# A hybrid decoder block on eight cores: close of the RWKV mixer and tail in one block, attention by halves, key norms as a column per head

## The edit

The close of the mixer and the tail become one block: each engine goes from one to the other with no barrier. The weights of `out` are rounded and split (in place in the ring's slots) in `finish`. The second half of the memory's value columns is made by eight `wide` products of 512 columns (four in the last chunk, `finish` included, and four in the tail) instead of eight pieces in the last chunk and the close. In the tail the norm, q's turns, the scores, the softmax, the values and `wo` go by halves, the FFN's first group alternates units of gate and up, and the last down product ends half by half. The tail's ring opens its further slots one by one, and has eight in the end. From the third chunk on the key norms are made as one column per head: eight columns are squared-summed, rooted and inverted, copied out to 64 columns a head, and transposed back by TensorE into PSUM; the close does the same with the variances. ScalarE makes the decays' exponents ahead of the last level of merges, VectorE makes the keys a step sooner, and the products of a constant that nothing reads (`k.idle`) are gone from the chunks, the close and the tail.

```diff
+    def wide_product(self, pe, n):
+        part, m = divmod(n, 2)
+        pe.wait_ge(self.by_dve, done_by(MEM_DVE, f"wide_lo{min(part, 2)}"))
+        w_hi, w_lo = self.wide_rooms(min(part, 2))
+        own = slice(m * P, (m + 1) * P)
+        for i in range(2):
+            kt = 2 * part + i
+            w = 2 * (part - 2) + i if part >= 2 else i
+            for step, (h, weights) in enumerate(((self.h_hi, w_hi), (self.h_lo, w_hi), (self.h_hi, w_lo))):
+                ins = self.nc.tensor.matmul(self.bank[:, 6 + m, :], h[:, kt, own], weights[:, w, :],
+                                            start=(kt == 0 and step == 0), stop=(kt == KD - 1 and step == 2))
+        ins.then_inc(self.by_pe, 1)
...
@@ -1660,8 +1716,21 @@
             self.act_prep(c - 1, "keep_k")
         if c == len(EARLY):
             pe.wait_ge(t.v_kept, len(EARLY))
-        mm(bank[:, norm_bank(c), :], k.const["pair_ones"], t.t1[:, :, :].rearrange("p f t -> p (f t)"), start=True,
-           stop=True).then_inc(t.prep_pe, 1)
+        if c in EARLY:
+            mm(bank[:, norm_bank(c), :], k.const["pair_ones"], t.t1[:, :, :].rearrange("p f t -> p (f t)"), start=True,
+               stop=True).then_inc(t.prep_pe, 1)
+            return
+        for f in range(RT):
+            ins = mm(bank[:, norm_bank(c), 2 * f:2 * f + 2], t.t1[:, f, :], k.const["pair_ones"][:, 0:P:RN], start=True, stop=True)
+        ins.then_inc(t.prep_pe, 1)
+    def spread_norms(self, c):
+        nc, k, t = self.nc, self.k, self.t
+        self.dve_prep(c, "rate_bias")
+        for f in range(RT):
+            ins = nc.tensor.transpose(t.bank[:, 7, f * P:(f + 1) * P], t.norm_rows[:, f, :], k.const["ident"])
+        ins.then_inc(t.prep_pe, 1)
 
     def gates(self, c):
         nc, pe, k, t, bank, mm = self.nc, self.pe, self.k, self.t, self.t.bank, self.nc.tensor.matmul
...
+        if c not in EARLY:
+            self.dve_prep(c, "kk")
         for f in range(RT):
             ins = mm(bank[:, 6 + f // 2, (f % 2) * CUM:(f % 2 + 1) * CUM], t.sig_w[:, f * P:(f + 1) * P],
...
+        mm(bank[:, 0, :], const["pair_ones"], flat2(t.y[:, :, :]), start=True, stop=True).then_inc(t.close_pe, 1)
+        gla_rows.product(pe, bank[:, 4, :], 0, (2, 3))
         pe.wait_ge(t.close_act, at(CLOSE_ACT, "centred_sq", c))
-        mm(bank[:, 7, :], const["pair_ones"], flat2(t.ysq[:, :, :]), start=True, stop=True).then_inc(t.close_pe, 1)
-        gla_rows.product(pe, bank[:, 4, :], 0, (3,))
-        gla_rows.product(pe, bank[:, 5, :], 1, range(4))
-        for e in range(2):
-            memory.product(pe, LAST, 1, e)
-        for _ in range(4):
-            mm(bank[:, 0, :], const["ident"], k.idle, start=True, stop=True)
+        for f in range(RT):
+            ins = mm(bank[:, 2, 2 * f:2 * f + 2], t.ysq[:, f, :], const["pair_ones"][:, 0:P:RN], start=True, stop=True)
+        ins.then_inc(t.close_pe, 1)
+        gla_rows.product(pe, bank[:, 5, :], 1, (0, 1))
+        pe.wait_ge(t.close_dve, at(CLOSE_DVE, "inv_rows", c))
+        for f in range(RT):
+            ins = nc.tensor.transpose(bank[:, 3, f * P:(f + 1) * P], t.inv_rows[:, f, :], const["ident"])
+        ins.then_inc(t.close_pe, 1)
...
-                if c:
+                if c == LAST:
+                    keys.act_prep(c, "keep_k")
+                    memory.wide_product(pe, 0)
+                elif c:
...
             pe.wait_ge(t.fin_dve, at(FIN_DVE, "state_sum", prev))
-        if c:
+        if 0 < c < LAST:
             memory.product(pe, c - 1, 1, 1)
         if nxt is not None:
             keys.bonus(nxt)
         chunk_h(c)
-        if c and nxt is not None:
-            mm(bank[:, 1, :], const["ident"], k.idle, start=True, stop=True)
         if c == 0:
             memory.norm_tensor(pe, 1)
...
         keep_u(c)
-        memory.keep(act, LAST, 0)
+        gla_rows.round(act, 1)
+        tail.open_roots(act)
+        for n in range(2):
+            tail.round_out(act, n)
         act.wait_ge(t.fin_pe, at(FIN_PE, "outputs", c))
         copy(t.y[:, :, :], t.flat(1)).then_inc(t.fin_act, 1)
 
     def close(c):
         act.wait_ge(t.close_dve, at(CLOSE_DVE, "centred", c))
         fn(t.ysq[:, :, :], t.y[:, :, :], ACT.Square).then_inc(t.close_act, 1)
-        memory.keep(act, LAST, 1)
-        memory.round_w(act, LAST, 1)
         act.wait_ge(t.close_pe, at(CLOSE_PE, "variances", c))
-        fn(t.yroot[:, :, :], t.flat(7), ACT.Sqrt, scale=1.0 / RN, bias=k.eps[:, 2:3]).then_inc(t.close_act, 1)
+        fn(t.yroot, bank[:, 2, 0:RH], ACT.Sqrt, scale=1.0 / RN, bias=k.eps[:, 2:3]).then_inc(t.close_act, 1)
+        memory.wide_round(act, 2)
+        act.wait_ge(t.close_dve, at(CLOSE_DVE, "written", c))
+        tail.round_mix(act)
...
+            if lv == LEVELS[-1] and nxt is not None:
+                keys.decays(nxt)
             for n, g in enumerate("ab"):
...
@@ -2132,8 +2223,6 @@
                 if c >= 2:
                     act.wait_ge(t.fin_pe, at(FIN_PE, "removed", c - 2))
                 copy(t.px[c % 2][HALVES[1], :, :], t.p[c % HELD][HALVES[1], :, :]).then_inc(t.core_act, 1)
-                if nxt is not None:
-                    keys.decays(nxt)
         if nxt is not None:
             keys.bonus(nxt)
             keys.keep_keys(nxt)
...
+        if c not in EARLY:
+            self.done(nc.vector.tensor_scalar(t.norm_roots, t.norm_roots, 1e-12, None, ALU.max))
+            self.own(c, "root_max")
+            self.done(recip(t.norm_inv, t.norm_roots))
+            return
         self.done(nc.vector.tensor_scalar(t.t2[:, :, :], t.t2[:, :, :], 1e-12, None, ALU.max))
         self.own(c, "root_max")
         self.done(recip(t.t2[:, 0:RT // 2, :], t.t2[:, 0:RT // 2, :]))
@@ -2230,13 +2324,22 @@
     def norms(self, c):
         nc, dve, k, t, bank, par, tt = self.nc, self.dve, self.k, self.t, self.t.bank, self.k.par, self.nc.vector.tensor_tensor
         stt, recip = nc.vector.scalar_tensor_tensor, nc.vector.reciprocal
-        self.done(recip(t.t2[:, RT // 2:RT, :], t.t2[:, RT // 2:RT, :]))
+        if c in EARLY:
+            self.done(recip(t.t2[:, RT // 2:RT, :], t.t2[:, RT // 2:RT, :]))
+            return
+        self.own(c, "inv_norm0")
+        self.done(nc.vector.tensor_copy(t.norm_rows[:, :, :].rearrange("p f t -> p (f t)").rearrange("p (h i) -> p h i", i=RN),
+                                        wide(t.norm_inv, RN)))
 
     def unit_keys(self, c):
         nc, dve, k, t, bank, par, tt = self.nc, self.dve, self.k, self.t, self.t.bank, self.k.par, self.nc.vector.tensor_tensor
         stt, recip = nc.vector.scalar_tensor_tensor, nc.vector.reciprocal
-        self.own(c, "inv_norm1")
-        self.done(tt(t.kk[:, :, :], t.kk[:, :, :], t.t2[:, :, :], ALU.mult))
+        if c in EARLY:
+            self.own(c, "inv_norm1")
+            self.done(tt(t.kk[:, :, :], t.kk[:, :, :], t.t2[:, :, :], ALU.mult))
+        else:
+            dve.wait_ge(t.prep_pe, at(PREP_PE, "norms_spread", c))
+            self.done(tt(t.kk[:, :, :], t.kk[:, :, :], t.flat(7), ALU.mult))
 
...
         own_close("centred")
         dve.wait_ge(t.close_act, at(CLOSE_ACT, "centred_sq", c))
         tt(y, y, t.gates[:, :, :], ALU.mult).then_inc(t.close_dve, 1)
-        memory.rest_w(dve, LAST, 1)
         dve.wait_ge(t.close_act, at(CLOSE_ACT, "roots", c))
-        recip(t.yroot[:, :, :], t.yroot[:, :, :]).then_inc(t.close_dve, 1)
+        recip(t.yinv, t.yroot).then_inc(t.close_dve, 1)
         own_close("inv_std")
-        tt(y, y, t.yroot[:, :, :], ALU.mult).then_inc(t.close_dve, 1)
+        nc.vector.tensor_copy(t.inv_rows[:, :, :].rearrange("p f t -> p (f t)").rearrange("p (h i) -> p h i", i=RN),
+                              wide(t.yinv, RN)).then_inc(t.close_dve, 1)
+        dve.wait_ge(t.close_pe, at(CLOSE_PE, "spread", c))
+        tt(y, y, t.flat(3), ALU.mult).then_inc(t.close_dve, 1)
         own_close("normed")
         tt(t.r, y, t.bonus[:, :, :], ALU.add).then_inc(t.close_dve, 1)
-        for e in range(2):
-            memory.add(dve, LAST, e)
+        tail.rest_mix(dve)
+        dve.wait_ge(gla_rows.by_pe, 1)
...
-        if nxt is not None:
+            keys.norms(nxt)
             keys.biases(nxt)
         for lv, width in enumerate(MERGES):
             if 0 < lv < LEVELS[-1]:
...
             def _(pe):
                 rwkv_tensor(nc, pe, k, t, memory, gla_rows)
+                tail.tensor(pe)
 
             @block.scalar
             def _(act):
-                rwkv_scalar(nc, act, k, t, memory, gla_rows)
+                rwkv_scalar(nc, act, k, t, memory, gla_rows, tail)
+                act.wait_ge(gla_rows.by_pe, GLA_UNITS)
+                tail.scalar(act)
 
             @block.gpsimd
...
+MORE = 2
+LATE = 2
+LATE_SLOTS = FIRST + 10
+SPLIT = 3
...
+    def rest_out(self, dve, n):
+        dve.wait_ge(self.by_act, done_by(TAIL_ACT, f"out_hi{n}"))
+        self.nc.vector.tensor_tensor(self.ring.split_in_place(OUT_UNIT + n, HALF), self.ring.unit(dve, OUT_UNIT + n, HALF),
```

(145 more changed lines are left out.)

897 lines of the change are left out of this document (473 added, 424 removed).

## The program it belongs to

```python
def rwkv7_mixer(z, mu, w0, w2, a0, a2, g2, k_k, k_a, r_k, ln_g, ln_b):
    ...
    kk = (k * k_k).reshape(B, T, H, N)
    kk = kk / jnp.maximum(jnp.sqrt(jnp.sum(kk * kk, axis=-1, keepdims=True)), 1e-12)
    k = k * (1.0 + (a - 1.0) * k_a)
    ...
    y = rwkv7_scan(r_h, w_h, k_h, v_h, -kk, kk * a_h)
    mean = jnp.mean(y, axis=-1, keepdims=True)
    var = jnp.mean(jnp.square(y - mean), axis=-1, keepdims=True)
    y = (y - mean) * lax.rsqrt(var + RWKV_LN_EPS) * ln_g.reshape(H, N) + ln_b.reshape(H, N)
    bonus = jnp.sum(r_h * k_h * r_k, axis=-1, keepdims=True) * v_h
    y = (y + bonus).reshape(B, T, RWKV_WIDTH) * g.astype(f32)
    ...
def memory_cross_attention(h, mem_n, wq, wkv, wo):
    ...
    q = (h @ wq).reshape(B, T, MEM_HEADS, MEM_HEAD_DIM)
    k, v = jnp.split(mem_n @ wkv, 2, axis=-1)
    ...
    s = jnp.einsum('bthd,bmhd->bhtm', q, k).astype(jnp.float32) * (MEM_HEAD_DIM ** -0.5)
    p = jax.nn.softmax(s, axis=-1).astype(v.dtype)
    o = jnp.einsum('bhtm,bmhd->bthd', p, v).reshape(B, T, D_MODEL)
    return o @ wo

def swiglu_ffn(h, w_gate_up, w_down):
    gate, up = jnp.split(h @ w_gate_up, 2, axis=-1)
    return (jax.nn.silu(gate) * up) @ w_down

def hybrid_layer(x, mem, ...):
    z = rms_norm(x, norm_mix_g) @ w_in
    ...
    x = x + jnp.concatenate([o_gla, o_rwkv], axis=-1) @ w_out
    x = x + memory_cross_attention(rms_norm(x, norm_mem_x_g), rms_norm(mem, norm_mem_g), wq_mem, wkv_mem, wo_mem)
    x = x + swiglu_ffn(rms_norm(x, norm_ffn_g), w_gate_up, w_down)
    return x
```

## The kernel as it stood

| what | value |
|---|---|
| time of the two runs | 674.64 us and 700.86 us, median 687.75 us |
| the profiled execution, time | 673.16 us |
| its span, slowest core | 671.4 us (the eight cores: 659.9 to 671.4 us) |
| granted TensorE clock, that core | 0.968 |
| PE, DVE, ACT busy over the span | 92%, 67%, 53% |
| 300 to 420 us (chunks), PE / DVE / ACT busy | 117.3 / 95.2 / 75.0 us of 120 us |
| 490 to 520 us (close, barrier, out), PE busy | 24.6 of 30 us, clock 0.94 |
| 520 to 550 us (q, attention), PE busy | 25.2 of 30 us, clock 0.94 |
| 580 to 671 us (FFN), PE / DVE / ACT busy | 82.0 / 73.4 / 59.7 of 91 us, DMA 79% |

### Profiler output for the unedited kernel

The page is one execution under the profiler, slowest core; times in us unless marked ns, Lnnn a source line. Parts: engine busy times, 40 slices in busy tenths (PEclk is TensorE's granted clock), DMA queues, the critical chain, the costliest instruction groups (busy, mean ns, idle before and its releaser), DMA issues. The chain is left out here.

```text
span 671.4 us, 14805 instructions; the slowest of 8 cores (659.9 to 671.4 us)
## 1 busy us (share of the span) xinstructions
PE 617.1 (92%) x6362; PEld 524.3 (78%) x6362; DVE 447.5 (67%) x588; ACT 356.9 (53%) x513; POOL 119.3 (18%) x275
## 2 busy tenths in 40 slices
PE   5989999999999968899999999899997888999994
PEld 4978798988887847697888879798864666888883
DVE  4454664346695858668788787853758636898883
ACT  5446643234634466556575665532527436877772
POOL 1320000000000716340725345242000000000000
PEclk9999999999999979689999999999998989999998
DMA  8503340115021027100031004003249947799980
GB/s 247 178 1 98 107 129 29 32 31 157 32 82 50 5 76 256 18 10 11 10 120 26 11 10 136 10 10 135 65 136 283 343 178 250 221 316 341 346 281 31
DMA packets 35122, 80.66 MB, mean 120 GB/s; under 512 B 19905, under 2 KB 21106, under 8 KB 28274
## 3 DMA queue, kind: packets, MB, share of 16 engines
q1 hardware_dynamic: 35058, 79.72, 37.7%
HBM read 78.14 MB, written 1.57 MB: 119 GB/s over the span
## 5 line engine op out<-in xcount | busy, mean ns | idle before, releaser
L2853 DVE TENSOR_TENSOR tail_w_lo<-ring,tail_w_hi 128x2048 fp32r<-128x2048 f32 x43 | 97.7, 2289 | 20.3 <-ACT tail_w_hi L2771 20.2
L2771 ACT CAST tail_w_hi<-ring 128x2048 fp32r<-128x2048 f32 x43 | 81.8, 1913 | 24.8 <-PE banks L2651 15.5
L2162 POOL TENSOR_TENSOR shared<-shared 64x14 f32<-64x14 f32 (+6 forms) x112 | 38.2, 341 | 297.7 <-DMA shared<-raw_blocks 289.6
L653 PE MATMUL banks<-proj_h_hi,proj_w_hi 128*128 128x512 f32 (+1 forms) x184 | 68.4, 372 | 0.0
L653 PE MATMUL banks<-proj_h_lo,proj_w_hi 128*128 128x512 f32 (+1 forms) x184 | 67.2, 365 | 0.0
L653 PE MATMUL banks<-proj_h_hi,proj_w_lo 128*128 128x512 f32 (+1 forms) x184 | 67.2, 365 | 0.0
L718 ACT CAST proj_w_hi<-proj_w 128x512 fp32r<-128x512 f32 x52 | 29.6, 619 | 62.0 <-PE banks L653 38.2
L2648 PE MATMUL banks<-tail_w_hi,tail_a_hi 128*128 128x512 f32 (+1 forms) x120 | 46.2, 390 | 5.8 <-DVE tail_a_lo L2858 2.9
L2648 PE MATMUL banks<-tail_w_hi,tail_a_lo 128*128 128x512 f32 (+1 forms) x120 | 45.2, 382 | 0.0
L936 DVE TENSOR_TENSOR proj_w_lo<-proj_w,proj_w_hi 128x512 fp32r<-128x512 f32 x48 | 33.3, 735 | 15.8 <-ACT proj_w_hi L718 15.7
L653 PEld LDWEIGHTS banks<-proj_h_hi,proj_w_hi 128*128 128x128 f32 x184 | 34.8, 189 | 5.9 <-issue 0.6
(11 more groups left out here) (432 smaller groups left out, 1671.9 us busy)
## 6 DMA issues: line engine op xcount, KB each, us to landing
ring<-in_units SPq DMA_DIRECT2D x53, 1024.0 KB, 12.2
proj_w<-in_w_in SPq DMA_DIRECT2D x14, 512.0 KB, 4.1
proj_w<-in_w_in SPq DMA_DIRECT2D x24, 256.0 KB, 4.5
z_rwkv<-in_x SPq DMA_DIRECT2D x8, 512.0 KB, 10.1
mem_rows_tok<-in_mem SPq DMA_DIRECT2D x2, 512.0 KB, 8.4
consts<-in_consts SPq DMA_DIRECT2D x1, 514.0 KB, 11.7
raw_blocks<-consts SPq DMA_DIRECT2D x8, 64.0 KB, 2.2
shared<-raw_blocks SPq DMA_DIRECT2D x8, 64.0 KB, 2.2
```

Source lines behind the costliest of these rows:

```text
L653: mm = nc.tensor.matmul(bank[:, u, h, 0:width], a[:, kt, :], b[:, kt, cols], start=(kt == 0 and m == 0), stop=(kt == KD - 1 and m == 2))
L2162: tt(product, y[:, above, j:j + 1].to_broadcast(shape), y[:, j:j + 1, after].to_broadcast(shape), ALU.mult).then_inc(t.solving, 1)
L2771: copy(w_hi[:, (n - first_unit) % SPLIT, :], raw[:, 0, :]).then_inc(w_rounded, 1)
L2853: tt(w_lo[:, u, :], ring.unit(dve, n, UNIT)[:, 0, :], w_hi[:, u, :].bitcast(F32), ALU.subtract).then_inc(w_split, 1)
```

## Timing with the edit

The edit saved 3.3% of the run time.

The changed kernel took 653.92 us in the median of 11 runs, the kernel before 679.47 us in the median of 10 runs on the same chip. The ratio of the two is 0.9666, with a 95% interval of 0.9618 to 0.9714: 3.3% faster, some 22 us. The profiled execution took 651.61 us. (Both medians contain runs in which some cores had a lower clock; the ratio leaves them out.)

A forecast was written before the change was run, and what follows sets the result against it. It took TensorE to bound the chunks, and a serial chain over TensorE, ScalarE and VectorE the close to gate. 3 + 1.7 + 3.4 - 2 + 6.5 + 5.5 + 5.5 + 1.5 = 25 us, from 673 to 648 us; range 637 to 662 us.

The forecast's parts named there:

- The barrier and out: Close to q: ScalarE's idle until 503.15 us goes, 3.4 us; out with split weights and half a norm, 6.5 us less.
- The close: Reciprocal of 3.35 us becomes a tiny one and a copy, 1.7 us less; out's weight work before y's copy, perhaps 2 us more.
- q and attention: End of q to wo's start, 19.1 us: by halves, with two wide products of 1.4 us as filling, 13.5 us, 5.5 us less.
- wo to gate: From wo's end to gate, 551.01 to 568.46 us with 10.9 us of products: 5.5 of the 6.5 us idle go.
- The end: At the kernel's end, the last half product and norm give 1.5 us.
- The chunks: Smaller reciprocals in six of eight chunks: VectorE gains some 2.5 us a chunk, TensorE 0.5 us, 3 us in all.
- the ring: Shorter middle leaves it less time to fill, FFN waits on transfers, transposes add 1.5 us a chunk: end at 668 us.

## Afterwards

### Why the prediction was right in its sum, and where its terms were off

**The main cause.** The kernel became 3.3% faster (653.92 us against 679.47 us in the medians, ratio 0.9666, 0.9618 to 0.9714) because waits, many of them filled with products that nothing reads, went out of the serial chain from the close of the mixer to the FFN's first group. In the slowest cores of the two profiles the stages from the last chunk's copy of w to the FFN's first turn are shorter by 2.6, 6.0, 8.3 and 2.8 us, 19.8 us of the 21.6 us between the spans. In them TensorE stood still for 14.0 us before and 6.9 us after, and 12.9 us of unread products became none, while its other work took 79 us in both. That the changes inside the chunks (norms, keys, exponents, unread product) had no part in it was shown by undoing them under the new close and tail: that kernel took 649.70 us, 0.960 of the kernel before (0.948 to 0.972), no slower than the whole change. Within the 19.8 us, runs show 4.7 to 6.0 us for the single block (what putting two back costs) and 1.6 us for the interleaving of the attention's halves; how the rest divides is read from the traces and wasn't tried piece by piece.

**The sum.** Forecast were 25 us; measured were about 22 us. It came out near in part by luck, because misses in both directions cancelled: attention won more than forecast, wo to gate and the end less, and the chunks nothing. In the two profiles chance helped too, as the stage ahead of the chunks, which the change doesn't touch, was 5.0 us shorter.

**The barrier and out: 3.4 and 6.5 us forecast.** Before, ScalarE rounded the mix at 503.15 us, 3.4 us after it was written; after, it does so 0.03 us later. From rounding to q it was 16.1 us and is 10.0 us. Both sizes hold, but the barrier's had another reason than the one given. These rows of the kernel before (start, length, what) show the centring of y, and then what the block waited for:

```profile
490.14 0.69 DVE L2324 SCALAR_TENSOR_TENSOR shared<-banks,shared 128x512 f32<-128x512 f32 x1 [2.92 <-PE banks L1841]
...
499.04 0.69 DVE L2334 TENSOR_TENSOR z_r<-shared,z_rwkv 128x512 f32<-128x512 f32 x1
499.28 3.59 PE L1851 MATMUL banks<-consts 128*128 128x512 f32 x8
499.65 0.74 DVE L1376 TENSOR_TENSOR mem_v_tok<-mem_v_tok,banks 128x256 f32<-128x256 f32 x2
```

TensorE's last work in the block were the close's four unread products (eight instructions, to 502.87 us), and in all eight cores ScalarE began 0.27 to 0.28 us after they ended; the row of its wait of 8.26 us, too, names TensorE's queue (PEq) as what ended it. VectorE was done at 500.39 us. So by these rows some 2.5 of the 3.4 us are these products and not the barrier; a kernel that drops them and keeps the barrier wasn't run. With two blocks put back in the changed kernel and nothing else, the stretch from rounding to q grew to 14.7 to 16.0 us, so having no barrier is worth 4.7 to 6.0 us in the changed kernel, and not only its wait: ScalarE stood still for 3.2 us until VectorE had subtracted a unit, and TensorE's next twelve products took 4.6 us instead of 2.8 us at the lower clock that followed. The Trainium skill, "TensorE: Matmul & The Clock Gate", section "HAM oscillation — how this bites in real kernels", says that waits of TensorE make the products after them cold; in this place the trace agrees.

**The close: a gain of 1.7 us and a loss of 2 us forecast.** Measured from the last copy of w to the rounding of the mix are 2.6 us less, and the wait between the mix's writing and its rounding fell by 3.4 us; so the close itself got 0.8 us longer, against 0.3 us forecast. Both of its terms were larger than forecast: from the last copy of w to the centring of y it took 10.9 us (479.23 to 490.14 us) and takes 14.2 us (478.12 to 492.30 us), and from there to the written mix 9.6 us and now 7.1 us. The reciprocal of 3.35 us did become one of 0.20 us and a copy of 0.43 us, and the multiply then waited 2.2 us for TensorE's transposes, which stand behind six useful products of the GLA mixer's rows (494.75 to 497.10 us) in TensorE's order. The copy of y came at 489.55 us, behind two casts of 1.9 us and a table load of 1.28 us, and the centring at 492.30 us, behind two subtractions of 2.3 us. That this order is what costs it is read from the rows and wasn't tried.

**q and attention: 5.5 us forecast, 8.3 us measured.** The term was too small, for a reason other than the one given. With the attention in one piece again the stretch was 25.1 us and not 23.5 us: the interleaving by halves is worth 1.6 us, where the forecast had it carry the term together with the two wide products. By the traces the 8.3 us are made up so: TensorE's idle time fell by 4.6 us, five unread products of 4.3 us gave way to two wide ones of 2.8 us, and the remaining 2.2 us are the same products at a higher clock; the 1.6 us lie somewhere among these. From the start of q to the start of wo its waits were 5.4 us before and are 0.7 us after, in these rows of the waits of each kernel (what waited for what: us in total, times, longest):

```profile
PE banks L2661 <- DVE tail_e L2898: 2.4, 1, 2.4
PE banks L2661 <- DVE tail_q L2888: 1.6, 1, 1.6
...
PE banks L2688 <- DVE tail_qT L2890: 0.9, 1, 0.9
PE banks L2648 <- DVE tail_o_lo L2858: 0.5, 1, 0.5
```

```profile
PE banks L2888 <- ACT tail_pT L3032: 0.7, 1, 0.7
```

q goes through ScalarE and no longer waits behind a subtraction of a weight unit on VectorE, and the softmax, 4.9 us between scores and turn before, has useful products under it. The granted clock from the start of q to the start of wo was 0.95 before and is 1.00 after. Neither the new order on VectorE nor the place of the wide products was put back alone.

**wo to gate: 5.5 us forecast, 2.8 us measured.** This step failed: it took for granted that the second norm hides under products. It doesn't. VectorE adds the first half at 541.48 us, then subtracts a weight unit for 2.28 us, and only then makes the gain; the gate starts at 546.40 us, 5.0 us after the last product of wo's first half and 1.8 us after that of its second, and it waits again for the unit split at 549.60 to 551.88 us. From wo's start to gate's start the kernel took 17.5 us and takes 13.5 us, 4.0 us less; from there to the FFN's first turn, 1.2 us of it are lost again. TensorE's waiting time in the stage was 5.2 us, 2.6 us idle and 2.6 us filled with three unread products, and is 2.1 us, all idle. The order is the program's: on VectorE the unit's split stands ahead of the gain.

**The end: 1.5 us forecast, 0.5 us measured.** The last turn to the end took 12.8 us and takes 12.2 us.

**The chunks: 3 us forecast, nothing measured.** A chunk did get 0.7 us shorter, 29.7 to 29.0 us, where 0.5 us a chunk was forecast. All of that is the product that nothing reads: put back, it made the period 29.9 us, and with full norms and two long reciprocals but without it the period was mostly 28.8 to 29.1 us. So the norms as columns, which took some 2.5 us a chunk from VectorE, gave TensorE nothing, as the bound was TensorE's. At full clock the whole walk over the chunks gained more than was forecast: the shortest core took 200.3 us before and 193.6 us after. But the gain was given back by the clock; over the eight cores the mean was 204.2 us and is 205.0 us. (How much goes so differs from execution to execution: with the same chunks and two blocks the mean was 198.9 us, with the attention in one piece 201.4 us.) In the changed kernel six of eight cores ran their first chunk in 36 to 42 us instead of 30 us; in the slowest core the clock was 0.50 (1.2 GHz) with PE busy 4.00 of 4 us, after a wait in which PE was busy 0.28 of 4 us. The prediction hadn't this step at all; its strongest way to no gain was the ring, and the ring was no limit: between 560 and 620 us PE was busy 60.00 of 60 us in all eight cores, with the DMA engines at 0.82 to 1.00.

**What stays open.** First chunks of 36 us or more came in 19 of 40 cores with the norms as columns and in 2 of 24 with full norms. But in the last interval between two copies of w low stretches came with either form, in 12 of 40 cores and in 10 of 24. With full norms and all else as changed the kernel took 649.14 us (0.961, 0.954 to 0.969), which doesn't stand apart from 0.9666 by the intervals. A 512-column product of constants just ahead of the columns didn't restore the clock (four of eight cores; 657.07 us), nor did one at the end of the chunk (four of eight; 657.47 us). So it is likely, not shown, that the column form brings the low stretches of the first chunks, and what in it would do so is not known.

### What to carry to other kernels

Read the serial chain between two dense stages first: a block's end and a weight split that begins after it cost 9 us here. Before a barrier is blamed, look at which engine came last to it and with what: here it was TensorE with products that nothing reads. An engine at 79% beside one at 98% didn't repay the work taken from it; ask instead what the busy engine does for nothing. And compare the granted clock by stretch and by core before a gain of a few us is believed or denied, since one low stretch (6 to 12 us on the first chunk) takes back as much as some ten chunks' savings of 0.7 us.

### What the runs showed of the hardware that was not expected

- TensorE stayed at clock 0.50 from 272 to 286 us (core 0 of the changed kernel) while it was busy 14.00 of 14 us, with 125 matmuls in the rows; with full norms a core did so from 439 to 456 us, busy 17.00 of 17 us. The Trainium skill, "TensorE: Matmul & The Clock Gate", section "What's actually happening", says that activity releases the throttle; in these stretches the traces don't agree, as the engine was active and the clock stayed, and the measurement decides.
- The Trainium skill, "TensorE: Matmul & The Clock Gate", section "Seeing it yourself", warns of a third clock level, 13/16, once three cores of a die run dense matmuls. The trace of the changed kernel's one profiled execution disagrees: the granted clock from 560 to 620 us was 1.00 in all eight cores, with PE busy 60.00 of 60 us. Other executions of it weren't profiled.
- A reciprocal of 128x512 took 3.35 us and one of 128x256 took 1.75 us, where a multiply of 128x512 took 0.69 us: nearly five times as long.
- Where a block ended, the engines went on 0.27 to 0.28 us after the last instruction of the engine that came last (four products on TensorE in the kernel before, all eight cores), and 0.3 us in the kernel with two blocks put back (a subtraction on VectorE). The rest of what looked like the barrier's price was that engine's work.
